# A hybrid encoder layer on eight cores: transposes of added halves, a joint first transfer, and a repacked memory with one more weight slot

**Profiler page.** How to read it: one execution, slowest core, us unless ns; L and a number is a source line. 1 busy time by engine, 2 the same in 40 slices (tenths; PEclk the granted TensorE clock), 3 DMA queues, 4 the chain that set the end, 5 groups by cost and what they waited for, 6 DMA issues and landing times.

```text
span 631.0 us, 6357 instructions; the slowest of 8 cores (622.5 to 631.0 us)
## 1 busy us (share of the span) xinstructions
PE 563.1 (89%) x2530; PEld 299.2 (47%) x2530; DVE 172.3 (27%) x267; ACT 188.1 (30%) x312; POOL 56.8 (9%) x71
## 2 busy tenths in 40 slices
PE   2999999999999999999999999999996776777675
PEld 1776666766666666565743433343431221222121
DVE  2695466485524862134111000000000000000000
ACT  3845684756417662234120100101100000000000
POOL 3030030302301320012002000000000000000000
PEclk9999999999999999999868888888899999999999
DMA  8999999998687899999899999999999999999995
GB/s 242 312 339 339 332 311 333 329 326 263 205 269 246 269 319 316 341 321 333 279 316 335 327 349 342 344 325 324 341 342 339 333 336 334 340 338 338 341 334 196
DMA packets 29093, 198.71 MB, mean 315 GB/s; under 512 B 3288, under 2 KB 4184, under 8 KB 5768
## 3 DMA queue, kind: packets, MB, share of 16 engines
q1 hardware_dynamic: 27792, 195.38, 93.2%
q0 software_dynamic: 752, 2.27, 1.5%
q10 hardware_dynamic: 520, 0.66, 0.3%
HBM read 197.38 MB, written 0.92 MB: 314 GB/s over the span
## 4 chain that ended last, share of the span: by engine, by line
PE 67%; DMA 29%; SPq 1%; ACT 1%; DVE 1%; POOL 1%; issue 1%; DVEq 0%; ACTq 0%
PE acc L678 29%; DMA raw_R<-in_w_gate_up 16%; DMA raw_R<-in_w_down 11%; PE acc L666 10%; PE acc L668 9%; PE acc L667 9%; PE aux L691 3%; DMA raw_R<-in_w_in 2%; PE acc L691 2%; PE aux L702 1%; PE aux L745 1%; PE aux L762 1%; PE aux L770 1%; SPq L495 1%; PE aux L746 1%
## 5 line engine op out<-in xcount | busy, mean ns | idle before, releaser
L678 PE MATMUL acc<-raw_R,x2T 128*64 128x512 f32 x544 | 138.9, 658 | 20.1 <-DMA raw_R<-in_w_gate_up 20.1
L666 PE MATMUL acc<-w_hi,xT 128*128 128x512 f32 x256 | 107.1, 418 | 12.6 <-DVE xT L1188 12.6
L668 PE MATMUL acc<-w_hi,xT 128*128 128x512 f32 x256 | 102.0, 398 | 0.0
L667 PE MATMUL acc<-w_lo_R,xT 128*128 128x512 f32 x256 | 101.9, 398 | 0.0
L1507 DVE TENSOR_TENSOR w_lo_R<-raw_R,w_hi 128x1024 fp32r<-128x1024 f32 x63 | 80.2, 1285 | 77.9 <-ACT w_hi L1163 77.6
L678 PEld LDWEIGHTS acc<-raw_R,x2T 128*64 128x64 f32 x544 | 39.9, 148 | 107.7 <-issue 79.7
L1163 ACT ACTIVATE w_hi<-raw_R 128x1024 fp32r<-128x1024 f32 x63 | 64.5, 1049 | 13.0 <-DMA raw_R<-in_w_in 8.2
L666 PEld LDWEIGHTS acc<-w_hi,xT 128*128 128x128 f32 x256 | 49.2, 192 | 39.4 <-issue 26.7
L1478 DVE TENSOR_TENSOR hT<-gate,acc 128x256 f32<-128x256 f32 x11 | 4.6, 422 | 221.5 <-ACT gate L1137 221.5
L1132 ACT ACTIVATE accs<-acc,rs 128x512 f32<-128x512 f32 x22 | 15.1, 688 | 144.5 <-PE acc L678 144.5
L668 PEld LDWEIGHTS acc<-w_hi,xT 128*128 128x128 f32 x256 | 49.2, 192 | 11.3
(11 more groups left out here) (193 smaller groups left out, 415.6 us busy)
## 6 DMA issues: line engine op xcount, KB each, us to landing
raw_R<-in_w_gate_up SPq DMA_DIRECT2D x64, 1024.0 KB, 32.5
raw_R<-in_w_in SPq DMA_DIRECT2D x39, 1024.0 KB, 22.9
raw_R<-in_w_out SPq DMA_DIRECT2D x16, 1024.0 KB, 7.3
raw_X<-in_w_gate_up SPq DMA_DIRECT2D x16, 1024.0 KB, 32.3
raw_R<-in_w_down SPq DMA_DIRECT2D x15, 1024.0 KB, 33.6
raw_W<-in_w_gate_up SPq DMA_DIRECT2D x8, 1024.0 KB, 31.2
raw_R<-in_xk_w SPq DMA_DIRECT2D x4, 1024.0 KB, 6.3
raw_R<-in_xv_w SPq DMA_DIRECT2D x4, 1024.0 KB, 10.8
```

The source lines that it names most:

```text
L666: pe.matmul(to, x_h, hi[:, k, :], start=first, stop=False)
L667: pe.matmul(to, x_h, lo[:, k, :], start=False, stop=False)
L668: mm = pe.matmul(to, x_l, hi[:, k, :], start=False, stop=last)
L678: mm = pe.matmul(bank(g)[k * T:(k + 1) * T, :], stationary(g, tiles[n]), raw_of(c)[:, k, :], start=i == 0, stop=n >= len(tiles) - KT)
```

**Timings so far.**

| what | value |
|---|---|
| median of 3 runs | 633.0 us (630.62 to 674.48) |
| the profiled execution | 632.87 us |
| its span (slowest core, core 5) | 631.0 us |
| spans of the 8 cores | 622.5 to 631.0 us |
| PE / PEld / DVE / ACT / POOL busy | 89% / 47% / 27% / 30% / 9% |
| bytes moved by DMA, mean rate | 198.71 MB, 315 GB/s |
| PE idle, waiting for w_gate_up in R slots | 20.1 us |
| PE idle, waiting for w_down in R slots | 15.4 us |
| PE idle before the first matmul | 12.6 us (with one more wait) |

**Reference program.**

```python
h = rmsnorm(x, attn_norm[l])
proj = h @ w_in[l]                       # 2048 -> 5120: q, k, v, xr, yr
q = rmsnorm(q...); k = rmsnorm(k...)     # per head, width 64
o_attn = diff_attention(q, k, v, rel_bias, lam)
h_rnn = rg_lru_branch(xr, ...)           # conv, gates, linear scan over tokens
o_rnn = rmsnorm(h_rnn * jax.nn.gelu(yr), rnn_out_norm[l])
x = x + jnp.concatenate([o_attn, o_rnn], axis=-1) @ w_out[l]
x = x + memory_cross_attention(rmsnorm(x, xattn_norm[l]), mem, ...)   # xk, xq, xv, xo
g, u = jnp.split(rmsnorm(x, ffn_norm[l]) @ w_gate_up[l], 2, axis=-1)  # 2048 -> 2 * 5632
x = x + (jax.nn.silu(g) * u) @ w_down[l]
```

**Patch.** Four things are done together.

1. Own groups: ScalarE copies only partitions 0 to 63 of the bank to `accs`, VectorE adds partitions 64 to 127 to them (`add_half`), and four transposes of 64 partitions (`turn_half`) take the place of the four products with `two`. The `d` groups and the pairs of `g` and `u` stay as they were.
2. The first transfer, `head`, holds one tile of weights and the first two tiles of x; a second, `head_2`, the other tile of the first chunk. `cols` is issued from ScalarE's queue instead of ahead of them.
3. The memory is laid out anew (`barred` shares `valid`'s place, `sums` moves, work tensors are packed), which gives one more 1 MB slot that is open from the start: R10. The former R10 is now R16, and R13 opens at `XQ_C + 2` instead of `KMT_C + 1`.
4. The steps of the keys move back (`KEY_LAG`), `k1` is read out later, `Y_C` moves by two chunks, and GpSimd's order of small steps changes.

```diff
-BY_TILE = (0, END - 1)
-KEY_LAG = [4, 2]
+KEY_LAG = [11, 6]
 KT_C = [LAST[f"k{i}"] + 9 + KEY_LAG[i] for i in range(2)]
-Y_C = LAST["yr1"] + 3
+Y_C = LAST["yr1"] + 5
...
-OPENS = {**{f"R{n}": -1 for n in (0, 1, 2, 3, 4, 5, 6, 7, 14, 15)}, "R8": LAST["xr0"] + 4, "R9": LAST["xr0"] + 4,
-         "R10": GATE_C[1] + HALF, "R11": OT_C[1] + 1, "R12": OT_C[1] + 1, "R13": KMT_C + 1,
+OPENS = {**{f"R{n}": -1 for n in (0, 1, 2, 3, 4, 5, 6, 7, 10, 14, 15)}, "R8": LAST["xr0"] + 4, "R9": LAST["xr0"] + 4,
+         "R16": GATE_C[1] + HALF, "R11": OT_C[1] + 1, "R12": OT_C[1] + 1, "R13": XQ_C + 2,
          **{n: LAST["xv"] for n in ("W0", "W1", "X0", "X1", "X2", "X3")}}
-X_LOADS = {0: (0, 2), 1: (2, 6), 2: (6, 10), 4: (10, 16)}
+X_LOADS = {0: (KT, 6), 2: (6, 10), 4: (10, KD)}
...
         def _(sp):
-            sp.dma_start(cols[:, :], A["cols"]).then_inc(cols_in, 16)
...
+                if c == 0:
+                    sp.dma_start(head, A["head"]).then_inc(x_in[0], 16)
+                    sp.dma_start(raw_tile(0, 1), A["head_2"]).then_inc(loaded[LOADED[0][0]], 16)
...
-            powers("k0")
+            powers("k0", "k1")
+            pool.wait_ge(y_squared, 1)
+            fold(y_sq, RT, y_sum, y_summed)
+            powers("r")
 
             b, r = AUX[("qk", 1)]
             pool.wait_ge(aux_free[b], r + 1)
             read_bias(1)
-            powers("k1")
-            pool.wait_ge(y_squared, 1)
-            fold(y_sq, RT, y_sum, y_summed)
-            powers("r", "o0", "q1")
+            powers("o0", "q1")
...
+            def first_wide():
+                for k in range(KT):
...
+                    pe.wait_ge(hi_ready, k + 1)
+                    pe.wait_ge(x_hi, k + 1)
+                    for b in range(TB):
+                        pe.matmul(to[b], x_h[b], hi, start=k == 0, stop=False)
+                    pe.wait_ge(lo_ready, k + 1)
+                    for b in range(TB):
+                        pe.matmul(to[b], x_h[b], lo, start=False, stop=False)
+                    pe.wait_ge(x_lo, k + 1)
+                    for b in range(TB):
+                        mm = pe.matmul(to[b], x_l[b], hi, start=False, stop=False)
+                return mm
...
+            def turn_half(to, n):
+                for f in range(4):
+                    mm = pe.transpose(to[:, f * T:(f + 1) * T], accs[0:T, n, f * P:(f + 1) * P], ident[0:T, 0:T])
+                return mm
...
-                    mm = turn(to, key[1] if kind == "d" else STAGE.index(g) % 2)
+                    if kind == "d":
+                        mm = turn(to, key[1])
+                    else:
+                        mm = turn_half(to, STAGE.index(g) % 2)
...
-                act.activation(accs[:, n % 2, :], bank(g)[:, :], ACT.Copy, scale=scale).then_inc(acc_free[BANKS[g][0][0]], 1)
+                act.activation(accs[0:T, n % 2, :], bank(g)[0:T, :], ACT.Copy, scale=scale).then_inc(half_ready, 1)
...
-                    if c == LAST[f"k{i}"] + LEAD:
+                    if c == (KT_C[0] + LEAD + 1 if i else LAST["k0"] + LEAD):
                         to_tok(f"k{i}", "x")
...
+            act.dma_start(cols[:, :], A["cols"]).then_inc(cols_in, 16)
+            act.wait_ge(x_in[0], 16)
+            act.activation(w_hi[:, 0, 0], raw_tile(0, 0), ACT.Copy).then_inc(hi_ready, 1)
+            act.wait_ge(cols_in, 16)
+            split_input(0, pair(srcT, 0), x_hi, "attn_norm")
+            act.wait_ge(loaded[LOADED[0][0]], LOADED[0][1])
+            act.activation(w_hi[:, 0, 1], raw_tile(0, 1), ACT.Copy).then_inc(hi_ready, 1)
...
+            def add_half(g, scale):
+                n = STAGE.index(g)
+                dve.wait_ge(half_ready, n + 1)
+                b, at = BANKS[g][0][0], accs[0:T, n % 2, :]
+                if scale is None:
+                    dve.tensor_tensor(at, acc[b][T:2 * T, :], at, ALU.add).then_inc(acc_free[b], 1)
+                else:
+                    dve.scalar_tensor_tensor(out=at, in0=acc[b][T:2 * T, :], scalar=scale, in1=at, op0=ALU.mult, op1=ALU.add)\
+                       .then_inc(acc_free[b], 1)
```

More of the change, by code:

```diff
@@ L181 @@
 AUX = {key: (n % 2, n // 2) for n, (_, key) in enumerate(STEPS)}
-PLACES = {**{f"R{n}": 64 + 8 * n for n in range(10)}, "R10": 196.875, "R11": 180.75, "R12": 188.75, "R13": 144, "R14": 204.875, "R15": 212.875,
-          "W0": 16, "W1": 24, **{f"X{n}": 32 + 8 * n for n in range(4)}}
-OPENS = {**{f"R{n}": -1 for n in (0, 1, 2, 3, 4, 5, 6, 7, 14, 15)}, "R8": LAST["xr0"] + 4, "R9": LAST["xr0"] + 4,
-         "R10": GATE_C[1] + HALF, "R11": OT_C[1] + 1, "R12": OT_C[1] + 1, "R13": KMT_C + 1,
+WORK = 140.875
+PLACES = {"R0": 116.875, "R7": 60.875, **{f"R{n}": 60.875 + 8 * n for n in (1, 2, 3, 4, 5, 6, 8, 9)}, "R10": WORK + 56.875, "R11": WORK + 32.75, "R12": WORK + 40.75,
+          "R13": WORK + 4, "R14": WORK + 64.875, "R15": WORK + 72.875, "R16": WORK + 48.875,
+          "W0": 12.875, "W1": 20.875, **{f"X{n}": 28.875 + 8 * n for n in range(4)}}
+OPENS = {**{f"R{n}": -1 for n in (0, 1, 2, 3, 4, 5, 6, 7, 10, 14, 15)}, "R8": LAST["xr0"] + 4, "R9": LAST["xr0"] + 4,
+         "R16": GATE_C[1] + HALF, "R11": OT_C[1] + 1, "R12": OT_C[1] + 1, "R13": XQ_C + 2,
          **{n: LAST["xv"] for n in ("W0", "W1", "X0", "X1", "X2", "X3")}}
 HALVED = [("xr0", 0), ("d1", KF // KT // 2 - 1)]
-X_LOADS = {0: (0, 2), 1: (2, 6), 2: (6, 10), 4: (10, 16)}
-X_LOAD_OF = [n for n, (a, b) in enumerate(X_LOADS.values()) for _ in range(a, b, KT)]
+X_LOADS = {0: (KT, 6), 2: (6, 10), 4: (10, KD)}
+X_LOAD_OF = [0] + [n + 1 for n, (a, b) in enumerate(X_LOADS.values()) for _ in range(a, b, KT)]
 def pair_of(c):
@@ L315, in build @@
             ones, sel, over, neghalf = sb("ones", [P, P]), sb("sel", [P, 2]), sb("over", [P, 4]), sb("neghalf", [P, 16])
-            valid, barred, share = sb("valid", [P, S]), sb("barred", [P, S]), sb("share", [P, 2])
+            valid, share = sb("valid", [P, S]), sb("share", [P, 2])
+            barred = valid
             cols, dcol = sb("cols", [P, NCOLS]), sb("dcol", [P, 88])
@@ L319, in build @@
             diag, sm = sb("diag", [T, T]), sb("sm", [P, 2, 8])
-            sums = sb("sums", [P, KT * S])
-        w_hi = at(16, "w_hi", [P, RING, KT, NB], F32R)
-        xT = at(32, "xT", [P, KD, XW], F32R)
+        w_hi = at(12.875, "w_hi", [P, RING, KT, NB], F32R)
+        xT = at(28.875, "xT", [P, KD, XW], F32R)
         raw = {s: at(kb, f"raw_{s}", [P, 2 * KT, NB]) for s, kb in PLACES.items()}
         w_lo = {s: at(kb, f"w_lo_{s}", [P, 2 * KT, NB], F32R) for s, kb in PLACES.items()}
-        srcT = at(128, "srcT", [P, KD, S])
+        src = at(122.875, "src", [P, NB + KD * S])
@@ L354, in build, with work @@
[L354 to L359, removed]
+        def work(kb, name, shape):
+            return at(WORK + kb, name, shape)
+        xo, x2T, tok = work(0, "xo", [P, KD, T]), work(0, "x2T", [P, KD, T]), work(4, "tok", [P, TB, NB])
+        kT, kmT = work(8, "kT", [P, 4, S]), work(8, "kmT", [P, XH, M])
@@ new lines, in build @@
+        bias, vm = work(12, "bias", [P, 4, S]), work(12, "vm", [P, TB, NB])
+        qT, sq = work(16, "qT", [P, H, 2 * T]), work(16, "sq", [P, KD, T])
+        q_sq, y_sum, sums = work(20, "q_sq", [P, 4, 2 * T]), work(20, "y_sum", [P, 2, T]), work(20, "sums", [P, KT * S])
+        qmT, qm_sq = work(20, "qmT", [P, XH, T]), work(21, "qm_sq", [P, XH, T])
+        h_own, xp = work(22, "h_own", [P, RT, T]), work(22, "xp", [P, 2, M])
+        yT, xpT = work(24, "yT", [P, RT, T]), work(24, "xpT", [P, 2, TB, 2 * T])
@@ new lines, in build @@
+        tok_sq = work(22, "tok_sq", [P, TB, NB])
+        onehot, bias_row, rel = work(26, "onehot", [NBUCK, ROW]), work(27.25, "bias_row", [H, ROW]), work(28.5, "rel", [NBUCK, H])
+        two_w, os_sq = work(26, "two_w", [P, 2, 2, T]), work(27, "os_sq", [P, 2, P])
+        ident_w, xoT, x_sum = work(26, "ident_w", [P, 2, 2 * T]), work(27, "xoT", [P, XH, T]), work(28, "x_sum", [P, 2, T])
+        xrT = [work(28.75, "xrT0", [P, HALF, CONV - 1 + S]), work(32.8125, "xrT1", [P, HALF, CONV - 1 + S])]
@@ new lines, in build @@
+        xc, ga, gx = work(36.875, "xc", [P, HALF, S]), work(40.875, "ga", [P, HALF, S]), work(44.875, "gx", [P, HALF, S])
+        gaw, gxw = work(48.875, "gaw", [P, RT, P]), work(52.875, "gxw", [P, RT, P])
+        x_sqs = work(40.875, "x_sqs", [P, KD, S])
+        oT, v, key_sq = work(28.75, "oT", [P, KD, T]), work(32.75, "v", [P, TB, NB]), work(32.75, "key_sq", [P, TB, NB])
+        lg, aT = work(36.75, "lg", [P, 2, 2, S]), work(40.75, "aT", [P, 2, 2, TB, T])
+        os, y_sq = work(42.75, "os", [P, 2, 2 * P]), work(42.75, "y_sq", [P, RT, T])
@@ L361, in build @@
+        hT, gate = work(12, "hT", [P, KF, T]), work(23, "gate", [P, 2, 4 * T])
+        x3_own, y_out = work(25, "x3_own", [P, KO, T]), work(27, "y_out", [P, KO, T])
         acc = [ctx.enter_context(nc.psum_tensor(f"acc{i}", [P, NB], F32)) for i in range(6)]
@@ L369, in build @@
         aux_done, aux_free = ([sem(f"{n}{i}") for i in range(2)] for n in ("aux_done", "aux_free"))
```

(97 more changed lines are left out.)

31 lines of the change are left out of this document (5 added, 26 removed).

**After the run.** The kernel now needs 1.1% less time.

The changed kernel takes 625.6 us (median of 4 runs, 625.37 to 626.63), the kernel before beside it 633.54 us. The ratio is 0.9893, 95% interval 0.9872 to 0.9913: 1.1% or 6.8 us less. A second set on another occasion gave 621.77 against 629.79 us, ratio 0.9875 (0.9855 to 0.9895), 7.9 us less.

A forecast was written before the change was run, and what follows sets the result against it. PE was taken to bound the kernel until about 270 us, then the weight transfers at 336 GB/s. Terms of 4.5 + 3.1 + 2 = 9.6 us off 633.0 gave 624 us, range 616 to 631.

The forecast's parts named there:

- Two limits follow one another: PE, never idle from 12.33 to about 270 us, holds transfers back; later weights at 336 GB/s set the rate.
- Turns, 4.5 us: PE's bound stretch: four transposes replace eight products, saving 0.53 us per turn over eight or nine turns, 4.5 us.
- Slot, 3.1 us: Weights ahead of PE: one more MB is 1.05 MB at 336 GB/s, worth 3.1 us.
- the slot R13, which opens later, takes little of it: Weight slots: R13's later opening takes little of the 3.1 us, since the new slot stands in for it.
- Start, 2 us: Before PE's first matmul at 12.33 us: one transfer carrying x and half the first weights gains 2 us.
- The strongest way to the other side: Later keys and the new hop make PE wait some 1 us at 17 turns; late R13 idles transfers; about 640 us.

**Why the prediction was right, and where a step missed.**

The prediction was 624 us, 9.6 us below the kernel before, as a sum of 4.5 us for cheaper turns (the steps that join the two halves of a sum and transpose it), 3.1 us for one more weight slot of 1 MB and 2 us for an earlier start. Measured were 625.6 us, 6.8 us less than the kernel before, and 7.9 us less on a second occasion. The main cause of the gain is that PE's turns became cheaper while PE held the transfers back: with the eight products a turn put back alone the kernel took 626.0 us, 4.0 to 5.1 us more than the changed kernel. The second is the slot: without it alone the kernel took 624.9 us, 2.6 to 3.7 us more.

- *Two limits follow one another; only what helps PE before the transfers are full again, or puts bytes ahead, moves the end.* Right, and shown. With the products put back PE was 7.2 us later once the first eight chunks of w_gate_up were done (chunk 151 of 364), but the end only 4.0 to 5.1 us later. Without the slot PE was no later at all at chunk 119, at 270 us, but the end was 2.6 to 3.7 us later.
- *Turns, 4.5 us: eight or nine turns that count, 0.53 us each.* Right in the sum: 4.0 to 5.1 us. Over the 11 turns up to chunk 119 PE saved 0.55 us each. How many of the 17 turns count at the end was an estimate, and no run shows it turn by turn. The price had been taken from a transpose of 128 partitions, 134 ns; one of 64 by 64 takes 98 ns at the turn of the first q group (chunk 26), which went from 1.03 to 0.39 us. The page "TensorE: Matmul & The Clock Gate" of the Trainium skill, Part 4 (PE-mode transpose), gives about 275 ns for the duration of a transpose of 128 by 128 in a kernel, in bf16; the 274 ns of this trace's float32 ones agree with it. Those of 64 by 64 last 235 ns, and the pitch of 98 ns shows how much of that overlaps.
- *Slot, 3.1 us, and the slot R13, which opens later, takes little of it.* Right in the size: 2.6 to 3.7 us, with 1.12 MB less moved by 300 us when the slot is left out, 3.3 us at 336 GB/s. That R13 costs little was not tested by a run of its own; it opens at about 297 instead of 280 us, where the DMA share is 0.98 to 1.00 on every core.
- *Start, 2 us.* This step failed. The first matmul came 4.5 us earlier, but on the same occasion only 0.7 us were left at the tenth chunk. The step left out what the pause between the first two chunks does to the clock. PE could begin the second chunk 1.5 to 1.7 us earlier, near the 2 us expected; but now it stood for 2 to 4 us ahead of it, and on all eight cores, in both profiled executions, the granted clock then was 0.50 (1.2 GHz) for 3.4 or 6.8 us; in the kernel before one core of eight had such a stretch. So the second chunk ended 0.8 and 0.1 us later than before. Over all kernels with the new start, the cores whose clock stayed up ended the tenth chunk at 40.1 us, those with 3.4 us of low clock at 41.7 and those with 6.8 us at 42.4 us; the kernel before ended it at 42.9 us. No run took the pause away, so the price of the clock rests on this comparison of cores. With the old transfers put back alone the kernel took 0.7 us more, within the intervals; that run kept most of the new start.
- *The strongest way to the other side: the later keys and the new hop from ScalarE to VectorE make PE wait.* Not in the sum, but half of it happened. The new hop cost no wait at any turn. The moved steps cost one wait of 1.34 us, for GpSimd's sum of yr's squares, and behind it on some cores 6.8 us at 1.2 GHz, worth 3.1 us on such a core. The moves alone made the kernel before 3.3 us slower; putting that one step two chunks later made the changed kernel 2.1 us faster, 619.3 us.

So the prediction left out a loss of about 2.1 us and put the start about 1 us too high. Both make the forecast gain too large, and they account for its distance from the measured one. The parts taken singly (5.1 + 3.7 + 0.7 - 2.1 = 7.4 us, each against the second set) stand 0.5 us below the 7.9 us of that set. Each of them is uncertain by 1 to 2 us, so that the sum closes this well is in part luck; PE's new order in the first chunk and R13 were not undone by themselves.

**What to carry to other kernels.**

Where a kernel passes from an engine's limit to the transfers' limit, sum only what is saved before the transfers are full again, and price each slot as the transfer time of its bytes. An earlier first product is worth no more than what the second and third chunk allow; look when those are ready, and what clock PE has after it has waited for them. When steps are moved to make room, read the waits of the engine that had none: a wait of a microsecond in a full stretch can cost its length and a stretch of low clock behind it.

**What the runs showed of the hardware.**

- A gap of 1.34 us in PE's work, followed by small products, was followed about 2 us later by a fall of the granted clock from 1.00 to 0.50 (2.4 to 1.2 GHz) for 6.8 us, but not on every core: on one and on two of eight in two executions of the changed kernel, on three with the moves alone, on two without the slot, on three with the old transfers and on none with the products put back, 11 of 48 in all. In the two executions without the gap, of the kernel before and with the sum of squares two chunks later, it was none of 16. The page "TensorE: Matmul & The Clock Gate" of the Trainium skill, Part 1, says that the clock follows how busy the array was lately and that the same kernel meets it in another phase from run to run; that cores with the same program differ here would fit.
- Gaps of 1 to 4 us between PE's first two chunks were followed by 3.4 or 6.8 us at 0.50 on 41 of 48 cores.
- The first products of a kernel take 0.63 us and start 0.43 us apart for 3 to 6 us in the kernel before, although the record of the granted clock says 1.00 there; the length of the products has to be read beside the record.
- At 0.50 a float32r product of 512 columns takes 0.63 us in the records instead of 0.40, and the next one starts 0.43 us later instead of 0.23.
- A float32 transpose is one record, a float32 product two: per tile of 64 tokens 98 ns against 258 ns at q0's turn, which is why a turn became cheaper by about half.
